# Attention: head turns in row halves beside half turns, and a tile's norm chain moved over the periods

### What does this kernel compute?

```python
sc = jnp.einsum('bjqhd,bkjnhd->bhjqkn', q_row, k_band).astype(jnp.float32) * scale
logits = (sc + bias[None]).reshape(b_, h, nqb, kw, kh * band)
p = jax.nn.softmax(logits, axis=-1)
o = jnp.einsum('bhjqkn,bkjnhd->bjqhd', p, v_band)
...
mix = head_rms_norm(jnp.concatenate([mix_a, mix_b, mix_c], axis=-1), head_norm_g[l])
x = x + mix @ w_out[l]
h = rms_norm(x, norm_ffn_g[l])
x = x + (jax.nn.silu(h @ w_gate[l]) * (h @ w_up[l])) @ w_down[l]
```

### What was edited?

The half turns can now be issued one at a time, and the head turns too, as eight transposes of 64 rows. At the end of an even period one list interleaves the twelve half turns of a pair, the eight head halves of a tile and the first two score products of the next period. The token turn goes from the odd period to the even one. On VectorE the sum of squares goes to the odd period, ahead of its second logits, and the normalising to the start of the next even period; on ScalarE the square goes to the start of the odd period, and the copy of tokens behind the first exponential of the even one. GpSimd squares the sums of exponentials of the next tile earlier. Head turns at the loop's end go behind the last values.

```diff
 ACT:
                 for m in range(SINGLE // 2, 16):
+                    if m % 2:
+                        head_square((m - 5) // 2)
+                    if m == 8:
+                        piece_hi(l, OUT_P)
+                    turned_odd(4 * m - 1)
+                    probs(4 * m)
                     if m % 2 == 0 and m >= 6:
                         tile_raw((m - 6) // 2)
-                    if m == 7:
-                        piece_hi(l, OUT_P)
-                    if m % 2:
-                        turned_odd(4 * m - 1)
-                        probs(4 * m)
-                    else:
-                        probs(4 * m)
-                        turned_odd(4 * m - 1)
                     probs(4 * m + 1)
-                    if m % 2 == 0 and m >= 4:
-                        head_square((m - 4) // 2)
 DVE:
                     if m % 2:
                         heads_copy((m - 3) // 2)
+                    elif m >= 6:
+                        head_norms((m - 6) // 2)
                     logits(4 * m)
                     if m % 2:
                         turned_even(4 * m - 2)
+                        head_sums((m - 5) // 2)
                         logits(4 * m + 1)
-                        head_norms((m - 5) // 2)
                     else:
                         logits(4 * m + 1)
                         turned_even(4 * m - 2)
                     logits(4 * m + 2)
                     logits(4 * m + 3)
-                    if m % 2 == 0:
-                        head_sums((m - 4) // 2)
                     turned_even(4 * m)
 PE:
+                def half_heads(tile, k, e):
+                    rows = slice(e * DH, (e + 1) * DH)
+                    mm = nc.tensor.transpose(B[TILE_BANK[tile]][:, k * P + e * DH:k * P + (e + 1) * DH], OC[rows, k, :],
+                                             IDENT[rows, rows])
+                    if k == NP - 1:
+                        mm.then_inc(o_turned, 1)
+                def half_turn(i, g, e):
+                    s, n = divmod(g, NCHUNK)
+                    t = 2 * i + s
+                    rows = slice(e * DH, (e + 1) * DH)
+                    mm = nc.tensor.transpose(B[2 + e][0:chunk_keys(t // 8, n), g * DH:(g + 1) * DH],
+                                             L[rows, t % 4, chunk(t // 8, n)], IDENT[rows, rows])
+                    if g == 2 * NCHUNK - 1:
+                        mm.then_inc(pt_full, 1)
+                def turn_halves_and_heads(i, tile, following):
+                    before = 2 * (l * 8 + tile)
+                    heads_ready(tile)
+                    half_heads(tile, 0, 1)
+                    pe.wait_ge(pt_dve, l * 32 + i)
+                    pe.wait_ge(pt_act, l * 32 + i)
+                    pe.wait_ge(p_made, l * 64 + 2 * i + 1)
+                    for g in range(3):
+                        half_turn(i, g, 0)
+                        half_heads(tile, g + 1, 1)
+                    pe.wait_ge(p_made, l * 64 + 2 * i + 2)
+                    half_turn(i, 3, 0)
+                    half_turn(i, 0, 1)
+                    half_turn(i, 4, 0)
+                    half_turn(i, 1, 1)
+                    half_turn(i, 5, 0)
+                    half_turn(i, 2, 1)
+                    scores_ready(following)
+                    score(following, 0, 0)
+                    half_turn(i, 3, 1)
+                    half_turn(i, 4, 1)
+                    pe.wait_ge(o_turned, before + 1)
+                    half_heads(tile, 0, 0)
+                    half_turn(i, 5, 1)
+                    half_heads(tile, 1, 0)
+                    score(following, 0, 1)
+                    half_heads(tile, 2, 0)
+                    half_heads(tile, 3, 0)
...
                 for m in range(SINGLE // 2, 16):
-                    scores(2 * m)
+                    if m % 2:
+                        score_terms(2 * m, 1)
+                    else:
+                        scores(2 * m)
                     scores(2 * m + 1)
                     turn_halves(2 * m - 1)
-                    if m % 2 == 0:
-                        turn_heads((m - 4) // 2)
+                    if m % 2 == 0 and m >= 6:
+                        turn_tokens((m - 6) // 2)
                     values(2 * m - 2)
                     values(2 * m - 1)
                     if m % 2:
-                        turn_tokens((m - 5) // 2)
-                    turn_halves(2 * m)
+                        turn_halves(2 * m)
+                    else:
+                        turn_halves_and_heads(2 * m, (m - 4) // 2, 2 * m + 2)
...
                 turn_halves(31)
-                turn_heads(6)
+                turn_tokens(5)
                 out_early(0, 4, 5)
                 values(30)
                 values(31)
+                turn_heads(6)
...
                 turn_heads(7)
+                out_early(1, 4, 5, 2, 3)
                 turn_tokens(6)
-                out_early(1, 4, 5, 2, 3)
```

More of the change, by code:

```diff
@@ L878, in _, with sums_squared @@
                         .then_inc(qk_lo, 1)
-                for t in range(8):
+                def sums_squared(t):
                     pool.wait_ge(p_made, l * 64 + 8 * t + 8)
@@ L883, in _ @@
                     nc.gpsimd.tensor_tensor(S2[:, :], SUM[:, t % 2, :], SUM[:, t % 2, :], ALU.mult).then_inc(o_eps, 1)
+                sums_squared(0)
+                for t in range(8):
                     pool.wait_ge(o_eps, l * 8 + t + 1)
@@ L888, in _ @@
                     nc.gpsimd.tensor_tensor(SR[:, 0:HA], SS[:, 0:HA], NHALF[:, 0:HA], ALU.pow).then_inc(o_rstd, 1)
+                    if t < 7:
+                        sums_squared(t + 1)
                     for n in {1: (0,), 5: (1,), 6: (2, 3)}.get(t, ()):
@@ L1225, in head_square @@
                 def head_square(tile):
-                    act.wait_ge(o_turned, l * 8 + tile + 1)
+                    act.wait_ge(o_turned, 2 * (l * 8 + tile + 1))
                     nc.scalar.activation(head_squares(tile),
@@ L1268, in _ @@
                     turned_odd(4 * m + 1)
-                tile_raw(5)
                 piece_hi(l, OUT_P + 1)
                 turned_odd(63)
+                tile_raw(5)
+                piece_hi(l, OUT_P + 2)
                 head_square(6)
-                piece_hi(l, OUT_P + 2)
                 piece_hi(l, OUT_P + 3)
@@ L1822, in heads_copy @@
                     if tile:
-                        dve.wait_ge(o_turned, l * 8 + tile)
+                        dve.wait_ge(o_turned, 2 * (l * 8 + tile))
                     nc.vector.tensor_copy(OC[:, :, :], B[VALUE_BANK][:, :].rearrange("p (k q) -> p k q", q=P))\
@@ L1863, in _ @@
                     logits(4 * m + 3)
-                    if m % 2 == 0:
-                        head_sums((m - 4) // 2)
                     turned_even(4 * m)
+                head_norms(5)
                 turned_even(62)
+                heads_copy(7)
                 head_sums(6)
                 head_norms(6)
-                heads_copy(7)
                 head_sums(7)
@@ L2378, in spatial, with scores_ready @@
                                      UV[:, 1, :, h * DH:(h + 1) * DH], start=True, stop=True).then_inc(sp_full, 1)
-                def scores(i):
-                    tile, c = divmod(i, 4)
-                    j, rr = TILES[tile]
+                def scores_ready(i):
                     if i > SINGLE + 1:
@@ L2393, in scores, with score, score_terms @@
                         pe.wait_ge(qk_lo, l * 16 + 8 + i + 1)
+                def score(i, n, e):
+                    tile, c = divmod(i, 4)
+                    j, rr = TILES[tile]
                     q0 = (2 * j + rr) * P
-                    for n, (qs, ks) in enumerate(((QH, KH_), (QH, KL), (QL, KH_))):
-                        for e in range(2):
[L2397 to L2403, removed]
+                    hp = slice(DH * e, DH * e + DH)
+                    qs, ks = ((QH, KH_), (QH, KL), (QL, KH_))[n]
+                    mm = nc.tensor.matmul(
+                        score_bank(i, e).rearrange("p (r c) -> p r c", c=KC[j]), qs[hp, c, q0:q0 + P],
+                        grid(ks[hp, c, :])[:, 4 * rr:4 * rr + KR[rr], BAND[j]:BAND[j] + KC[j]],
+                        start=n == 0, stop=n == 2)
+                    if n == 2:
+                        mm.then_inc(s_full, 1)
+                def score_terms(i, first):
+                    for n in range(first, 3):
+                        for e in range(2):
+                            score(i, n, e)
+                def scores(i):
+                    scores_ready(i)
+                    score_terms(i, 0)
                 for k in range(4):
@@ L2475, in values, with heads_ready @@
                                 mm.then_inc(pv_done, 1)
-                def turn_heads(tile):
+                def heads_ready(tile):
                     pe.wait_ge(o_copied, l * 8 + tile + 1)
@@ L2483, in turn_heads @@
                         pe.wait_ge(bt_lo, l * 8 + 8)
+                def turn_heads(tile):
```

(18 more changed lines are left out.)

### What does the profiler show before the change?

One profiled execution on the slowest core, in us unless ns is written; L12 is line 12 of the kernel. 1 busy time (PEld: TensorE's weight loads), 2 busy tenths in 40 slices (PEclk: granted clock), 3 DMA queues, 4 the chain that ended last, 5 costly groups with the idle time before them and its releaser, 6 DMA issues.

```text
span 2005.5 us, 28816 instructions
## 1 busy us (share of the span) xinstructions
PE 1981.8 (99%) x10528; PEld 1647.2 (82%) x10528; DVE 1530.2 (76%) x2511; ACT 895.3 (45%) x1611; POOL 221.0 (11%) x156
## 2 busy tenths in 40 slices
PE   8999999999999999999999999999999999999998
PEld 7887788888888888888898877888888888888887
DVE  8847874799777777787777488567997777778877
ACT  7453873443333333444544549535333333344443
POOL 1221453100000000000013123630000000000000
PEclk9999999999999999999999999999999999999999
DMA  7965743124432338533477668331343233293333
GB/s 247 214 168 154 228 156 119 43 99 170 132 110 90 106 109 288 174 98 96 120 220 193 156 159 245 138 105 58 129 157 118 90 106 110 100 342 99 95 100 122
DMA packets 130988, 288.91 MB, mean 144 GB/s; under 512 B 12960, under 2 KB 17952, under 8 KB 130592
## 3 DMA queue, kind: packets, MB, share of 16 engines
q1 hardware_dynamic: 107584, 241.97, 37.0%
q0 software_dynamic: 10880, 20.97, 6.3%
q10 hardware_dynamic: 12384, 24.12, 3.4%
HBM read 227.77 MB, written 59.24 MB: 143 GB/s over the span
## 4 chain that ended last, share of the span: by engine, by line
PE 89%; DVE 6%; issue 2%; ACT 2%; DMA 0%; DVEq 0%; SPq 0%; ACTq 0%
PE bank L2249 27%; PE bank L2251 27%; PE bank L2250 27%; PE bank L2470 1%; PE bank L2398 1%; PE bank L2547 1%; DVE s_lo L1484 1%; DVE t_lo L1913 0%; PE bank L2492 0%; PE bank L2361 0%; PE bank L2485 0%; ACT logits L1189 0%; PE bank L2377 0%; DVE logits L1772 0%; DVE att_sq L1829 0%
## 5 line engine op out<-in xcount | busy, mean ns | idle before, releaser
L2249 PE MATMUL bank<-t_hi,s_hi 128*128 128x512 f32 (+1 forms) x1336 | 516.9, 387 | 0.8 <-DVE hid_cu L2026 0.5
L2250 PE MATMUL bank<-t_lo,s_hi 128*128 128x512 f32 (+1 forms) x1336 | 516.3, 386 | 0.0
L2251 PE MATMUL bank<-t_hi,s_lo 128*128 128x512 f32 (+1 forms) x1336 | 516.3, 386 | 0.0
L2249 PEld LDWEIGHTS bank<-t_hi,s_hi 128*128 128x128 f32 x1336 | 250.9, 188 | 52.4 <-DVE hid_cu L2026 1.3
L2251 PEld LDWEIGHTS bank<-t_hi,s_lo 128*128 128x128 f32 x1336 | 250.9, 188 | 50.9
L2250 PEld LDWEIGHTS bank<-t_lo,s_hi 128*128 128x128 f32 x1336 | 251.0, 188 | 50.7
L2249 PE MATMUL bank<-b_hi,s_hi 128*128 128x512 f32 x528 | 206.0, 390 | 0.1
L2251 PE MATMUL bank<-b_hi,s_lo 128*128 128x512 f32 x528 | 205.5, 389 | 0.0
L2250 PE MATMUL bank<-b_lo,s_hi 128*128 128x512 f32 x528 | 205.4, 389 | 0.0
L992 ACT ACTIVATE s_hi<-w_u 128x512 fp32r<-128x512 f32 x142 | 89.6, 631 | 233.1 <-PE bank L2251 175.6
L992 ACT ACTIVATE s_hi<-w_down 128x512 fp32r<-128x512 f32 x154 | 97.3, 632 | 201.9 <-PE bank L2251 199.9
(11 more groups left out here) (296 smaller groups left out, 3704.8 us busy)
## 6 DMA issues: line engine op xcount, KB each, us to landing
w_raw<-in_win SPq DMA_DIRECT2D x51, 512.0 KB, 5.8
w_g<-in_wg SPq DMA_DIRECT2D x44, 512.0 KB, 3.6
w_u<-in_wu SPq DMA_DIRECT2D x44, 512.0 KB, 4.5
t_raw<-hidden_t SPq DMA_DIRECT2D x88, 256.0 KB, 2.6
w_raw<-in_win POOLq DMA_DIRECT2D x40, 512.0 KB, 7.1
t_raw<-hidden_b SPq DMA_DIRECT2D x66, 256.0 KB, 2.6
hidden_b<-hid_g SPq DMA_DIRECT2D x60, 256.0 KB, 2.0
hidden_t<-hid_x SPq DMA_DIRECT2D x44, 256.0 KB, 2.0
```

The costliest lines, as they stand in the source:

```text
L2249: nc.tensor.matmul(bank, lh, rh, start=start, stop=False, skip_group_check=reopened)
L2250: nc.tensor.matmul(bank, lh, rl, start=False, stop=False, skip_group_check=reopened)
L2251: return nc.tensor.matmul(bank, ll, rh, start=False, stop=stop, skip_group_check=reopened)
```

### What were the times without the change?

| | |
|---|---|
| time, median of 3 runs | 2007.36 us (2007.29 to 2007.72) |
| profiled execution | 2007.3 us, span 2005.5 us |
| TensorE products, busy | 1981.8 us (99%) |
| TensorE weight loads, busy | 1647.2 us (82%) |
| VectorE, busy | 1530.2 us (76%) |
| ScalarE, busy | 895.3 us (45%) |
| GpSimd, busy | 221.0 us (11%) |
| the loop of the first layer, 230 to 270 us: products, VectorE, ScalarE busy | 39.1, 35.2, 35.9 of 40 us |
| granted clock there | 1.00 |

### What did the forecast say?

Loop bound by no single engine; ceiling about 8 us (up to 4 from head turns, 4 from the token turn's wait), much given back, leaving 1 to 5, middle 3: 2004.4 us, between 1997 and 2010.5.

### Did it help?

About level: a run takes 0.37% more time than it did.

| | before | after |
|---|---|---|
| median (both in one comparison) | 2007.48 us (2007.29 to 2007.72) | 2014.91 us (2014.62 to 2015.36) |
| ratio, 95% interval | | 1.0037 (1.0024 to 1.0050) |
| span of the profiled execution | 2005.5 us | 2012.8 us |
| TensorE products, busy | 1981.8 us | 1979.8 us |
| weight loads, busy | 1647.2 us | 1646.6 us |

The kernel became 7.4 us slower, while TensorE's busy time fell by 2 us. The difference is idle time on TensorE, the same in both layers. Three marks of the trace place it: the first scores of the first layer start at 199.3 us before and 199.1 us after, the last value product at 280.2 and 281.3 us, and the first token sum of the next norm at 335.0 and 338.5 us.

The account below looks back on a forecast made before the run.

Parts of the forecast that it names:

- the work behind the loop: After the loop to the layer's end: TensorE's work is gapless, so what the loop saves or loses reaches the end.
- the even period's 0.58 us: Even period of the loop: it takes over the token turn's 0.58 us from the odd period.
- the odd period gains almost nothing: Odd period: losing its token turn hardly helps, as the 0.69 us reduction pushes the exponential's end to 258.18.
- the shorter head turns: Head turns as eight halves: 0.24 us instead of 0.58, up to 0.34 a tile, about 4 us for twelve tiles.
- a gain of 0.1 to 0.4 us: Each of 12 pairs of periods: shorter head turns and half turns finished early for VectorE's copy, 1 to 5 us together.
- bound by no single engine: Attention loop, about 50 us a layer: TensorE, VectorE and ScalarE share buffers, each close to nine tenths busy.
- The slower end that the forecast named: Odd period: VectorE delays the exponential, TensorE waits 0.5 us more in 12 pairs, 2013 us; any slower result had 0.22.
- the mixed list: End of even periods: head halves at the pitch of alternating half turns save up to 0.34 us a tile.
- the waits for copied probabilities: TensorE's waits in the loop, 2.2 us a layer, were expected to stay.

### Why was the prediction wrong?

The forecast was 2004.4 us, in a range up to 2010.5, and likeliest faster; measured were 2014.91 us against 2007.48, slower by 0.37%. Two causes of about equal size make up the 7.4 us. Behind the loop, a job of GpSimd came to stand ahead of the last tile's norm: 3.9 us. In the loop, a turn of TensorE was taken from a period whose length VectorE and ScalarE set, and one was given to a period whose length TensorE sets: 3.6 us.

- **The cause that was not looked at: GpSimd behind the loop, 3.9 us.** The forecast took the work behind the loop as gapless, so that it would only pass on what the loop does. But the change also moves the seventh tile's head turn behind the last values, and its reduction starts at 282.84 us instead of 278.29. GpSimd does two weight splits, 4.75 us together, right behind the root for that tile's norm. They began at 285.70 instead of 281.73 us and now stood in front of the last tile's sum, which lay ready at 286.90 and was taken up at 290.42. TensorE's weight port waited 2.25 us for the last token turn (its products 1.82 us), in each layer. With one of the two splits moved behind the last tile's root, and nothing else, the time fell from 2014.91 to 2011.05 us.

- **The step that failed in the sum: the even period's 0.58 us; the loop loses 3.6 us in all.** The forecast said that the odd period gains almost nothing from losing its token turn, since the reduction holds back the exponential that the half turns need, and that the even period takes the 0.58 us over. Both are what happened, and they already add up to a loss: 0.58 less at most 0.34 for the shorter head turns is at least 0.24 us for a pair of periods, or 2.9 us for 12. The text then dropped the 0.58 and counted a gain of 0.1 to 0.4 us. From the first twelve half turns of an even period to those of the next odd one the trace shows 4.00 us before (251.16 to 255.16) and 4.35 after (251.68 to 256.03). From there to those of the next even period it shows 4.48 before (255.16 to 259.64) and 4.51 after (256.03 to 260.54): the token turn and its wait of 0.41 us are gone there, and a wait of 0.63 us for the exponential has come. Over the first layer's six pairs the even periods grow by 0.98 us together, though the first of them takes no token turn over and shrinks by 0.41; the odd ones grow by 0.28. That is 1.3 us a layer; the seventh tile's head turn, which leaves the loop, should have saved 0.6 and did not, so the loop loses about 1.9 us a layer.

- **What holds each period.** The forecast held the loop to be bound by no single engine. The runs show a bound for each period. The odd one is held by VectorE and ScalarE: with the reduction ahead of its second logits it took 4.51 us, with the reduction behind them 4.46 (and the kernel 2014.73 us, no gain), and before, when the normalising stood there, 4.48. With the reduction cut from 0.68 to 0.17 us, on top of the split moved, the period took 4.01 us and the kernel 2006.34, another 4.7 us less, about the time of before. So TensorE's lost turn could give nothing there. The even period is held by TensorE: with its normalising on VectorE cut from 0.69 to 0.28 us instead, the kernel stayed at 2010.99, against 2011.05 with the split alone.

- **The slower end that the forecast named** was the first half of this: an exponential late by 0.5 us in 12 pairs, 2013 us. The mechanism is in the trace with 0.51 to 0.68 us, but in the odd period it only eats what the token turn and its wait set free; the loop's 3.6 us come with the even period's turn. The range ended at 2010.5, short of this named end, and the loss behind the loop came on top. That 2013 lies near the measured time is luck.

- **Right:** the mixed list, the one that interleaves half turns, head halves and score products. The forecast gave it at most 0.34 us a tile; with the head turns whole and nothing mixed the kernel took 2019.76 us, 4.85 us more, or 0.40 us a tile. Part of that may be the score products that moved with it. In the trace four whole turns load their weights in 0.42 us, 0.105 each; twelve half turns take 0.36 us until the next load, 0.03 each, so the two halves that do the work of one whole turn take 0.06. The Trainium skill's page "TensorEngine Tiling (Array Packing)", section Theoretical Speedup, gives up to twice the rate where the small dimension is 64 or less. The trace agrees, with a ratio of about 1.75. Right too was that the waits for copied probabilities stay (2.2 us a layer before, 2.3 after).

What stays open: whether another place for the reduction, in an even period for instance, would do better with the rest of the change. It was not tried.

### What carries over to other kernels?

When a step is moved between two stretches, add it to the one that takes it as well as taking it from the one that gives it, and ask which engine ends last in each; a stretch that another engine holds gives nothing back. Follow a moved step to the end of its chain on every engine, the slow ones too: on an engine that works its list in order, a long job that was harmless ahead of a late input is on the path when its start slips by a few microseconds. And cut suspected operations short, one at a time, in two places: like savings of VectorE time (0.51 and 0.41 us) gave 4.7 us in one period and nothing in the next.

### What did the runs show of the hardware?

On GpSimd the root of 128x8 values took 1.64 us, eight times the 0.20 us of a product or sum of the same size. A weight split of 128x1024 took about 2.4 us there. VectorE does a split of 128x512 in 0.69 us where it was fastest (other groups of that size took 1.1 and 1.6 us on average), which makes an estimate of 1.4 us for the double size, a ratio of 1.7. The Trainium skill's "GPSIMD Engine Reference", section Performance versus the Vector engine, states 1.96 for an addition of two operands of 2048 elements; the estimate agrees roughly.

A score product and half turns that use other rows and another bank go side by side: in the mixed list a product of 352 columns starts at 254.70 us and lasts 0.41 us, and three products of half turns run from 254.75 to 255.09 us beside it.
